# Naming the second tile's experts on GpSimd, with VectorE marking only the places

## The chip, the cores and the metric

The kernel runs on one core of a Trainium2 chip. The metric is the device time of one execution in microseconds (us). A core has TensorE (matmuls, PE in the profile), VectorE (DVE), ScalarE (ACT), GpSimd (POOL) and SyncE (SP, which issues plain DMAs), and 16 DMA engines. GpSimd issues the indirect DMAs (gathers) of this kernel.

## The reference

One step of a decoder layer for 512 prompt tokens and 64 sample tokens (8 sequences of 8). The layer is a Mamba-2 branch and a sparse-attention branch merged into the residual, and then PEER, a retrieval over 128 x 128 = 16384 experts of one neuron each. The change touches only PEER, of which this is the core:

```python
q = (h @ peer_wq).reshape(n, PEER_HEADS, 2, PEER_HALF)              # 8 heads, 2 halves
s = jnp.einsum('nhcd,hckd->nhck', q, peer_sub_keys)
top_s, top_i = lax.top_k(s, 16)                                     # per half
cand_s = (top_s[:, :, 0, :, None] + top_s[:, :, 1, None, :]).reshape(n, PEER_HEADS, -1)
cand_i = (top_i[:, :, 0, :, None] * 128 + top_i[:, :, 1, None, :]).reshape(n, PEER_HEADS, -1)
best_s, best_pos = lax.top_k(cand_s, 16)
experts = jnp.take_along_axis(cand_i, best_pos, axis=-1)
g = jax.nn.softmax(best_s, axis=-1)
act = jax.nn.gelu(jnp.einsum('nd,nhkd->nhk', h, peer_u[experts]))
return jnp.einsum('nhk,nhkd->nd', g * act, peer_v[experts])
```

Each token thus needs 128 rows of `peer_u` and 128 rows of `peer_v`, each of 1024 floats.

## The kernel before

**Tiles and groups.** The 576 tokens are five tiles: four of 128 prompt tokens and one of 64 sample tokens. Tokens stand on the partitions. Tiles 0 and 1 pass through all stages of the layer first (group a), then tiles 2, 3 and 4 (group b). Within a group the stages are norm, conv, ssd, zgate, bs (gate and project the Mamba branch), kv, qk, cmp_prompt, attn_prompt, the merge, out and query. After group b come the stages of the sample tokens and a last stretch that holds PEER alone. Conv, ssd, zgate and bs of a group share one block, without a meeting of the engines between them; from kv on each stage is a block of its own.

**The expert ring.** PEER of the earlier tiles runs under the stages of the later ones. The class `Experts` holds one order of 1152 places, each a gather of one expert row for all tokens of a tile: "u" places (row of `peer_u`, then a dot product with h on VectorE, `dot_u`, line 3768) and "v" places (row of `peer_v`, then a weighted sum in PSUM by TensorE, `sum_v`, line 3671, four v places at a time). Places 0 to 155 are all u, 0 to 127 of tile 0 and from 128 on of tile 1. From place 156 on, four u of tile 1 alternate with four v of tile 0. GpSimd issues the gathers (line 3604) into a ring of 14 rooms. The gather of a place waits until the room's earlier user is done: for place p of the first 156 that is the dot of place p - 14.

**Hooks.** Each stage of group b has a number of hooks and a share of places: conv has 60 places in 24 hooks (places 0 to 59), ssd 28 in 16 (60 to 87), zgate 56 in 17 (88 to 143), bs 46 in 16 (144 to 189), kv 22 (190 to 211), qk 30 in 10 (212 to 241), cmp_prompt 10 in 4 (242 to 251), attn_prompt 100. At each hook an engine does the steps that lie at the hook's places, in its own instruction order, between the instructions of the stage. On GpSimd a hook first issues every gather whose room was freed at a place before the hook's first (`gather_until`), and then does the hook's own steps. The places set the order within an engine; only semaphores tie the engines together.

**Ranks between dots.** Tiles 1 and 3 are "looped": their scores lie in DRAM, and the ranks of each of the 8 heads are taken between dots of the tile before (`lay_out`, lines 3442 to 3450). For tile 1 `rank_place(0, 9 * h + step)` is `20 + 30 * h + step`. So for head h VectorE takes the top 16 of the two halves at place 21 + 30 h (`rank_scores`, `rank_halves`), the top 16 of their 256 sums at 24 + 30 h (`rank_sums`), and names the experts at 27 + 30 h (`name_head`, which calls `name_experts`, lines 3063 to 3080); ScalarE turns the names into gather indices at step 9, which is place 50 + 30 h (`index_head`). The places of naming are 27 and 57 (conv), 87 (ssd), 117 (zgate), 147 and 177 (bs), 207 (kv) and 237 (qk). The first gather that needs head h's indices is the one of tile 1's row 16 h, whose place is 128 for head 0 and later for the others.

**Naming.** The position of each winner among the 256 sums is split in two 4-bit numbers; each is compared with 0 to 15 (`k.hit`, 128 x 2 x 16 x 16, line 3072), the hits are multiplied by the indices of the half's top 16 (`k.at` made floats in `k.atf`, line 3076), summed (line 3078, `k.pick`), and put together as 128 * first + second (line 3079, `k.expert`). The functions `mark_places` (line 1799: the part on VectorE up to the comparison) and `name_marked` (line 1812: the rest, written for GpSimd) are there before the change; stage_query of both groups uses them for tiles 0 and 2. GpSimd has no reduction along the free axis here, so `name_marked` halves the 16 hits four times by adding (line 1822).

**Around it.** In conv VectorE applies three taps for each of 24 channel tiles (line 547) and TensorE projects them (line 363); ScalarE copies the projection out and makes the silu (fill, lines 479 to 496, ahead of the taps; silu, lines 509 and 511, behind them; ScalarE's hook f stands before its fill of channel tile f). In ssd GpSimd itself makes two products per unit (lines 643 and 653), and VectorE weighs the decay matrix with a PSUM operand (line 808). In zgate VectorE makes one product per channel tile (line 968, `zb_prod`); TensorE's first gate of bs (line 1023) waits for the last of them and for the silu. VectorE's products of bs (lines 1078, 1080) wait for a reciprocal that rests on a sum over all channel tiles (line 914); TensorE's gate(2) waits for the first of these.

Of the kernel before, what the change touches and what calls it, by code (L numbers as in the profile page):

```python
# [14 lines left out]
P = 128  # L15
# [29 lines left out]
TOPK = 16  # L45
SCALE = HD ** -0.5
PH = 8
# [1751 lines left out]
def mark_places(v, own, k, hit):  # L1799


    v.tensor_scalar(k.half[:, 0], k.pos[:], 4, None, ALU.logical_shift_right)
    own(v.tensor_scalar(k.half[:, 1], k.pos[:], TOPK - 1, None, ALU.bitwise_and))
    own(v.tensor_copy(k.halff[:], k.half[:]))
    for c in range(2):
        one = k.halff[:, c].rearrange("p (i a) -> p i a", a=1).broadcast_to([P, TOPK, TOPK])
        io = k.iotaf[:].rearrange("p (a j) -> p a j", a=1).broadcast_to([P, TOPK, TOPK])
        last = v.tensor_tensor(hit[:, c], one, io, ALU.is_equal)  # L1808
    return last


def name_marked(gp, own, k, h, at, hit, atf, pick):


    own(gp.tensor_copy(atf[:], at))  # L1815
    for c in range(2):
        where = atf[:, c].rearrange("p (a j) -> p a j", a=1).broadcast_to([P, TOPK, TOPK])
        last = gp.tensor_tensor(hit[:, c], hit[:, c], where, ALU.mult)
    own(last)
    half = TOPK // 2  # L1820
    while half:
        own(gp.tensor_tensor(hit[:, :, :, 0:half], hit[:, :, :, 0:half], hit[:, :, :, half:2 * half], ALU.add))
        half //= 2
    own(gp.tensor_scalar(pick[:], hit[:, 0, :, 0], float(PKEYS), None, ALU.mult))
    return gp.tensor_tensor(k.expert[:, h, :], pick[:], hit[:, 1, :, 0], ALU.add)
# [1207 lines left out]
def top16(v, own, values, tops, ats):  # L3033

    n = len(values)
    for e in range(2):
        part = slice(8 * e, 8 * e + 8)
        for j in range(n):
            last = v.max(tops[j][:, part], values[j])  # L3039
        own(last)  # L3040
        for j in range(n):
            last = v.max_index(ats[j][:, part], tops[j][:, part], values[j])
        own(last)
        if e == 0:
            for j in range(n):
                last = v.match_replace(out=values[j], in_to_replace=tops[j][:, part], in_values=values[j], imm_value=NEG)
            own(last)


def rank_halves(v, own, k, scores):  # L3050

    top16(v, own, scores, [k.top[:, c] for c in range(2)], [k.at[:, c] for c in range(2)])
# [282 lines left out]
class Experts:  # L3335
# [12 lines left out]
    def __init__(self, nc, k, ctx, looped):  # L3348
        self.nc, self.k, self.looped = nc, k, looped
        before = [k.share[n] for n in ("norm", "conv", "ssd", "zgate", "bs", "kv", "qk", "cmp_prompt")]  # L3350
        self.spread = sum(before), sum(before) + k.share["attn_prompt"]
        sb = lambda n, s, d=F32: ctx.enter_context(nc.sbuf_tensor("e_" + n, s, d))
        sem = lambda n: ctx.enter_context(nc.semaphore("e_" + n))
        self.ring = sb("ring", [P, self.NR, D])
        self.rooms = [self.ring[:, i, :] for i in range(self.NR)]
        self.h = sb("h", [P, 2, D])
        self.x1, self.row = sb("x1", [P, D]), sb("row", [P, D])
        self.idx, self.named, self.rw = sb("idx", [P, 2, P], U32), sb("named", [P, 2, P]), sb("rw", [P, 2, P])
        self.idxT, self.wT = sb("idxT", [P, 2, P], U32), sb("wT", [P, 2, P])
        self.dot, self.wn = sb("dot", [P, 2, P]), sb("wn", [P, P])  # L3360
        self.wz = sb("wz", [P, 32 * (WRING + 1)])
        self.ss = sb("ss", [P, 2])
        self.mean, self.root, self.rstd = (sb(n, [P, 1]) for n in ("mean", "root", "rstd"))
        self.s = sb("s", [P, 2, 2, PKEYS])
        self.fold = self.s[:, 0, 0, 0:NS]
        self.ring_in = [sem(f"ring_in{i}") for i in range(self.NR + sum(self.MORE.values()))]
        self.h_in = sem("h_in")
        self.s_in = [sem(f"s_in{i}") for i in range(2)]
        (self.row_in, self.x1_in, self.y_out, self.staged, self.dotted, self.gelud, self.weighed, self.turned,
         self.routed_v, self.filled, self.summed, self.added, self.squared, self.averaged, self.rooted, self.scaled,  # L3370
         self.y_done, self.own_s, self.ranked, self.shifted, self.exped, self.routed, self.half_squared) = (
            sem(n) for n in ("row_in", "x1_in", "y_out", "staged", "dotted", "gelud", "weighed", "turned", "routed_v",
                             "filled", "summed", "added", "squared", "averaged", "rooted", "scaled", "y_done", "own",
                             "ranked", "shifted", "exped", "routed",
                             "half_squared"))
        self.first_named = sem("first_named")
        self.head_named, self.head_indexed = sem("head_named"), sem("head_indexed")
        self.own = Link(nc.vector, self.own_s)
        self.lay_out()
        self.ahead = 0  # L3380
        self.open, self.done = 0, 0
        self.at = dict(pe=0, dve=0, act=0, pool=0)
        self.gathered = 0
        self.hooks, self.tokens, self.seen = 0, 0, None

    def lay_out(self):
# [42 lines left out]
        def put(name, place, step):  # L3429
            steps[name].setdefault(place, []).append(step)  # L3430

        squares = {}
        for t in range(TILES):
            last = self.u_at[P * t + self.ups(t) - 1]
            put("act", last + 1, lambda t=t: self.gelu(t))
            put("dve", last + 2, lambda t=t: self.weigh(t))
            put("pe", last + 3, lambda t=t: self.turn(t))
            put("act", last + 4, lambda t=t: self.stage_v(t))
            assert self.v_at[P * t] > last + self.NR + 8
            if t + 1 in self.looped:  # L3440
                for h in range(PH):
                    at = lambda step: self.rank_place(t, 9 * h + step)
                    load = self.rank_place(t, h - 10) if h < 2 else self.rank_place(t, 9 * (h - 2) + 8)
                    put("pool", load, lambda t=t, h=h: self.load_scores(t + 1, h))
                    put("dve", at(1), lambda t=t, h=h: self.rank_scores(t + 1, h))
                    put("dve", at(4), lambda t=t, h=h: rank_sums(self.nc.vector, self.own, self.k, h))
                    put("dve", at(7), lambda t=t, h=h: self.name_head(h))
                    put("act", at(9), lambda t=t, h=h: self.index_head(t + 1, h))
                    assert at(9) < self.u_at[P * (t + 1) + TOPK * h]
                put("dve", self.rank_place(t, 72), lambda t=t: self.shift_all())  # L3450
                put("act", self.rank_place(t, 73), lambda t=t: self.exp_best(t + 1))
                put("dve", self.rank_place(t, 77), lambda t=t: self.share_all(t + 1))
                put("act", self.rank_place(t, 84), lambda t=t: self.stage_routes(t + 1))
            end = self.v_at[P * t + self.ups(t) - 4]
            put("dve", end + 1, lambda t=t: self.add(t))
            put("act", end + 3, lambda t=t: self.square(t))
            squares[t] = end + 3
            put("dve", end + 4, lambda t=t: self.average(t))
            put("act", end + 5, lambda t=t: self.take_root(t))
            put("dve", end + 6, lambda t=t: self.scale(t))  # L3460
            put("pool", end + 24, lambda t=t: self.store_y(t))
            if t + 1 < TILES:
                put("pool", end + 48, lambda t=t: self.load_x1(t + 1))
# [320 lines left out]
    def rank_scores(self, tile, h):  # L3784
        dve = self.nc.vector
        count = self.looped.index(tile) * PH + h
        dve.wait_ge(self.s_in[count % 2], 16 * (count // 2 + 1))
        if h == 0:
            dve.wait_ge(self.staged, tile)
        rank_halves(dve, self.own, self.k, [self.s[:, count % 2, c, :] for c in range(2)])  # L3790
        dve.sem_inc(self.ranked, 1)

    def name_head(self, h):
        dve = self.nc.vector
        name_experts(dve, self.own, self.k, h)
        dve.sem_inc(self.head_named, 1)

    def shift_all(self):
        shift_best(self.nc.vector, self.own, self.k).then_inc(self.shifted, 1)
# [452 lines left out]
```

## Time and profile before

| | us |
|---|---|
| median of 3 runs | 2736.73 |
| lowest, highest | 2732.43, 2754.67 |
| profiled execution, its own time | 2731.78 |
| its span in the trace | 2729.8 |
| VectorE busy | 1461.5 |
| GpSimd busy | 1470.2 |
| TensorE busy | 2032.0 |

The page gives the busy time of each engine, the span in 40 slices, the DMA queues, the chain that ended last and the costliest groups of instructions. A group's last part is the idle time of its engine just before these instructions, and who ended it. The timeline lists instructions in order with start, length, engine, line, operation and tiles, and in brackets the idle time before them.

### The profile page before, as it was taken

The numbers are of one execution on the slowest core, as the hardware profiler recorded it, in microseconds if no ns is written. First come the engines' busy times: TensorE is split into PE (matmuls) and PEld (weight loads), VectorE is DVE, ScalarE is ACT, GpSimd is POOL, SyncE is SP. The second block draws the span as 40 slices with busy tenths as digits, with TensorE's granted clock in tenths as the row PEclk, the third lists the DMA queues.
The fourth block names the chain that finished last, engine by engine and source line by source line (L and its number), as shares of the span: only waits on it lengthen the run. The fifth ranks groups of instructions, "written<-read, shape, count | busy, mean of one in ns | idle before, by whom it ended". The sixth has DMA issues, their size and how long they took to land. (4 is left out here: it accounts for less than half of the span.)

```text
span 2729.8 us, 31629 instructions
## 1 busy us (share of the span) xinstructions
PE 2032.0 (74%) x10995; PEld 1292.5 (47%) x10995; DVE 1461.5 (54%) x3506; ACT 673.7 (25%) x2035; POOL 1470.2 (54%) x1493
## 2 busy tenths in 40 slices
PE   7999989987977889998989946765366766645044
PEld 6788875656655656654444623333144443111010
DVE  3331013326898976457641559778876665106910
ACT  4441016313547320015540112321011110001000
POOL 1120000006456666556654777777877777557775
PEclk9999989988997899989989967876589897778577
DMA  5314455344896899988889979999999999999998
GB/s 181 108 63 139 138 193 202 136 171 162 303 346 196 307 408 376 339 333 332 333 320 403 357 247 380 411 393 343 400 375 411 412 410 389 401 397 404 409 409 320
DMA packets 209780, 843.32 MB, mean 309 GB/s; under 512 B 25752, under 2 KB 32728, under 8 KB 190104
## 3 DMA queue, kind: packets, MB, share of 16 engines
q0 software_dynamic: 170912, 644.95, 61.9%
q1 hardware_dynamic: 38712, 196.36, 19.3%
q8 instruction: 89, 1.46, 0.2%
q14 instruction: 67, 0.55, 0.1%
HBM read 821.80 MB, written 23.54 MB: 310 GB/s over the span
## 5 line engine op out<-in xcount | busy, mean ns | idle before, releaser
L3604 POOL DMA_INDIRECT e_ring<-in_peer_u,e_idx x523 | 611.3, 1169 | 299.5 <-DVE e_dot L3768 143.0
L3768 DVE CUSTOM_DVE_ANT_0 e_ring<-e_ring,e_h 128x1024 f32<-128x1024 f32 x523 | 635.6, 1251 | 64.7 <-PEq L1156 22.0
L3604 POOL DMA_INDIRECT e_ring<-in_peer_v,e_idxT x487 | 506.1, 1039 | 256.5 <-issue 134.5
L3671 PE MATMUL ps<-e_ring,e_wz 128*32 128x512 f32 x1948 | 322.3, 712 | 259.7 <-DMA e_ring<-in_peer_v,e_idxT 146.0
L3671 PEld LDWEIGHTS ps<-e_ring,e_wz 128*32 128x32 f32 x1948 | 67.4, 122 | 416.6 <-issue 412.5
L363 PE MATMUL ps<-hT_ahead,wb 128*128 128x320 f32 x384 | 110.9, 443 | 0.3 <-DMA wb<-in_weights 0.3
L363 PEld LDWEIGHTS ps<-hT_ahead,wb 128*128 128x128 f32 x384 | 73.1, 195 | 29.6 <-issue 2.9
L1815 POOL CAST ra_atf<-ra_at 128x32 f32<-128x32 uint32 x8 | 1.7, 211 | 150.5 <-DVE ra_hit L1808 150.5
L3812 DVE TENSOR_TENSOR e_x<-e_x,ps 128x512 f32<-128x512 f32 x10 | 6.4, 684 | 139.0 <-PE ps L3671 139.0
L1180 POOL MEMSET inda<- 128x256 f32 x1 | 0.3, 311 | 147.7 <-POOLq L4071 147.7
L3671 PE MATMUL ps<-ring_pair,e_wz 128*32 128x512 f32 x152 | 62.7, 730 | 15.6 <-DMA e_ring<-in_peer_v,e_idxT 10.2
L642 POOL TENSOR_TENSOR sa_xdt<-xnata,dt 128x512 f32<-128x512 f32 x8 | 8.3, 1042 | 114.3 <-ACT hT_ahead L509 98.4
L547 DVE SCALAR_TENSOR_TENSOR ca_acc<-ca_in,vcol,ca_acc 128x256 f32<-128x256 f32 x72 | 34.9, 485 | 60.1 <-ACT ca_acc L492 58.4
L1648 DVE TENSOR_REDUCE apb_nmax<-ps 128x2 f32<-128x768 f32 (+1 forms) x32 | 34.9, 1090 | 47.4 <-PE ps L1540 47.4
L894 PE MATMUL ps<-hT_ahead,wb 128*128 128x320 f32 x192 | 56.1, 447 | 0.0
L2980 DVE COPY as_pT<-ps 128x512 f32<-128x512 f32 x40 | 27.3, 690 | 52.5 <-PE ps L2849 52.3
L547 DVE SCALAR_TENSOR_TENSOR cb_acc<-cb_in,vcol,cb_acc 128x344 f32<-128x344 f32 x72 | 41.7, 579 | 24.6 <-ACT cb_acc L492 22.9
L2173 PE MATMUL ps<-ss_bsel,ss_xde 64*128 64x512 f32 x64 | 39.6, 700 | 19.2 <-POOL ss_bsel L2145 9.4
L3671 PE MATMUL ps<-ring_more,e_wz 128*32 128x512 f32 x76 | 45.8, 737 | 7.9 <-DMA e_ring<-in_peer_v,e_idxT 7.9
L363 PE MATMUL ps<-hTa,e_ring 128*128 128x256 f32 x224 | 50.7, 380 | 0.0
L3039 DVE MAX8 top<-sq_s 128x8 f32<-128x128 f32 x16 | 3.9, 285 | 86.5 <-ACT sq_s L3290 86.1
L3604 POOL DMA_INDIRECT ring_pair<-in_peer_v,e_idxT x38 | 40.1, 1055 | 16.7 <-issue 10.7
(778 smaller groups left out, 4623.1 us busy)
## 6 DMA issues: line engine op xcount, KB each, us to landing
wb<-in_weights SPq DMA_DIRECT2D x65, 1024.0 KB, 7.4
e_ring<-in_weights SPq DMA_DIRECT2D x36, 1024.0 KB, 4.9
wb<-in_late_weights SPq DMA_DIRECT2D x6, 2048.0 KB, 10.6
room<-in_late_weights SPq DMA_DIRECT2D x6, 2048.0 KB, 15.4
h<-in_weights SPq DMA_DIRECT2D x10, 1024.0 KB, 8.5
xs<-in_weights SPq DMA_DIRECT2D x9, 1024.0 KB, 8.1
e_ring<-in_peer_u,e_idx POOLq DMA_INDIRECT x523, 8.7
e_ring<-in_peer_v,e_idxT POOLq DMA_INDIRECT x487, 11.4
```

Of the source, the lines that this page charges most:

```text
L363: last = nc.tensor.matmul(k.ps[:, f % 2, 0:N], w[:, kk, c:c + P], k.hT[:, kk, 0:N], start=(kk == 0), stop=(kk == KD - 1))
L547: last = v.scalar_tensor_tensor(out=dst, in0=src, scalar=wc, in1=dst, op0=ALU.mult, op1=ALU.add)
L642: gp.tensor_tensor(v3(xdt), x3, by_head(k.dt[:, t0 + c, hs], P), ALU.mult).then_inc(xdt_done, 1)
L894: last = mm(k.ps[:, f % 2, 0:N], w[:, kk, :], k.hT[:, kk, 0:N], start=(kk == 0), stop=(kk == KD - 1))
L1648: v.tensor_reduce(nmax[:, 2 * d:2 * d + 2], k.ps[:, 0:2, 0:width(d)], AX.X, ALU.max, negate=True).then_inc(maxed, 1)
L2173: mm(k.ps[:, 2 + q % 2, :], xde[:, f * P:f * P + P], bsel[:, j % 2, seqs(i), :].rearrange("p b n -> p (b n)"), start=True, stop=True).then ...
L2980: v.tensor_copy(pT[:, 4 * i:4 * i + 4, :], k.ps[:, n % 2, :].rearrange("p (q c) -> p q c", q=4)).then_inc(p_copied, 1)
L3039: last = v.max(tops[j][:, part], values[j])
L3604: nc.gpsimd.indirect_dma_start(out=self.room(place), out_offset=None, in_=k.peer_u if kind == "u" else k.peer_v, in_offset=off).then_inc(s ...
L3671: last = nc.tensor.matmul(k.ps[32 * b:32 * b + 32, self.SUMS + i, :], self.wz[:, at:at + 32], self.room(self.v_at[n])[:, 512 * i:512 * i + ...
L3768: v.tensor_tensor_reduce(uu, uu, self.h[:, tile % 2, :], 1.0, 0.0, ALU.mult, ALU.add, self.dot[:, tile % 2, t:t + 1]).then_inc(self.dotted, 1)
L3812: last = v.tensor_tensor(self.x1[:, c], self.x1[:, c], k.ps[:, self.SUMS + i, :], ALU.add)
```

## The change

Only the heads of tile 1 (t == 0 in `lay_out`) change. VectorE does `mark_head` in the place of `name_head`: the first three small operations and the two comparisons. GpSimd does `name_on_pool` eight places later: it waits for the mark and runs `name_marked`. ScalarE's `index_head` moves from place 50 + 30 h to place 41 + 30 h, and it waits for the naming (`head_named`), as before. VectorE's `rank_scores` of the next head (and of tile 3's first head) waits for GpSimd's naming of the one before, since it overwrites `k.at`. Tile 3 is as it was.

```diff
+        self.head_marked, self.pool_s = sem("head_marked"), sem("pool")
+        self.own_pool = Link(nc.gpsimd, self.pool_s)
...
-                    put("dve", at(7), lambda t=t, h=h: self.name_head(h))
-                    put("act", at(9), lambda t=t, h=h: self.index_head(t + 1, h))
-                    assert at(9) < self.u_at[P * (t + 1) + TOPK * h]
+                    if t == 0:
+                        put("dve", at(7), lambda h=h: self.mark_head(h))
+                        put("pool", at(7) + 8, lambda h=h: self.name_on_pool(h))
+                        named = at(7) + 14
+                    else:
+                        put("dve", at(7), lambda h=h: self.name_head(h))
+                        named = at(9)
+                    put("act", named, lambda t=t, h=h: self.index_head(t + 1, h))
...
         if h == 0:
             dve.wait_ge(self.staged, tile)
+        if count and count <= PH:
+            dve.wait_ge(self.head_named, count)
...
+    def mark_head(self, h):
+        mark_places(self.nc.vector, self.own, self.k, self.k.hit).then_inc(self.head_marked, 1)
+
+    def name_on_pool(self, h):
+        k, pool = self.k, self.nc.gpsimd
+        pool.wait_ge(self.head_marked, h + 1)
+        name_marked(pool, self.own_pool, k, h, k.at[:], k.hit, k.atf, k.pick[:, 0]).then_inc(self.head_named, 1)
```

The function that it newly calls on GpSimd:

```python
def name_marked(gp, own, k, h, at, hit, atf, pick):
    own(gp.tensor_copy(atf[:], at))
    for c in range(2):
        where = atf[:, c].rearrange("p (a j) -> p a j", a=1).broadcast_to([P, TOPK, TOPK])
        last = gp.tensor_tensor(hit[:, c], hit[:, c], where, ALU.mult)
    own(last)
    half = TOPK // 2
    while half:
        own(gp.tensor_tensor(hit[:, :, :, 0:half], hit[:, :, :, 0:half], hit[:, :, :, half:2 * half], ALU.add))
        half //= 2
    own(gp.tensor_scalar(pick[:], hit[:, 0, :, 0], float(PKEYS), None, ALU.mult))
    return gp.tensor_tensor(k.expert[:, h, :], pick[:], hit[:, 1, :, 0], ALU.add)
```

## Rows read from the trace of the kernel before

**Rows 1.** The page, first part: busy time, share of the span, instructions.
```profile
PE 2032.0 (74%) x10995; PEld 1292.5 (47%) x10995; DVE 1461.5 (54%) x3506; ACT 673.7 (25%) x2035; POOL 1470.2 (54%) x1493
```
**Rows 2.** Stretches in conv, zgate, at the end: us, PE, PEld, DVE, ACT, POOL, PEclk, DMA.
```profile
750.00:800.00 50.00, 45.43 (x180) 32.14 (x180) 48.90 (x93) 25.21 (x111) 31.31 (x27) 0.97 0.94 347
...
950.00:1000.00 50.00, 44.10 (x185) 29.83 (x184) 39.96 (x84) 15.31 (x41) 38.92 (x32) 0.97 1.02 404
...
2600.00:2700.00 100.00, 51.93 (x308) 11.82 (x308) 3.05 (x6) 4.13 (x13) 76.20 (x83) 0.81 1.03 409
```
**Rows 3.** TensorE's idle times (timeline; the fourth is a group of 1000 to 1050).
```profile
820.15 0.80 PE L690 MATMUL ps<-mTb 128*128 128x128 f32 x2 [9.52 <-ACT BCs L511]
...
975.88 0.67 PE L3655 MATMUL ps<-ident,e_named 128*128 128x128 f32 x2 [5.02 <-DVE e_wn L3781]
...
993.49 4.54 PE L1023 MATMUL ps<-hT_ahead,wb 128*128 128x320 f32 x16 [0.88 <-ACT zs L949]
...
L1023 PE MATMUL ps<-hT_ahead,h 128*128 128x320 f32 x32 | 11.1, 509 | 12.1 <-DVE mTb L1080 12.1
...
1218.01 0.47 PE L1377 MATMUL ps<-ident,cpb_s 128*128 128x128 f32 x1 [2.97 <-DVE cpb_s L1449]
```
**Rows 4.** Timeline of VectorE: head 0 of tile 1 is named.
```profile
754.60 0.17 DVE L3065 CAST atf<-at 128x32 f32<-128x32 uint32 x1
...
755.28 0.76 DVE L3072 TENSOR_TENSOR hit<-halff,iotaf 128x256 f32<-128x256 f32 x2
...
757.95 1.23 DVE L3768 CUSTOM_DVE_ANT_0 e_ring<-e_ring,e_h 128x1024 f32<-128x1024 f32 x1 [0.19 <-DVE expert L3079]
```
**Rows 5.** Timeline of GpSimd: one head named there, in group a's stage_query.
```profile
610.85 0.21 POOL L1815 CAST ra_atf<-ra_at 128x32 f32<-128x32 uint32 x1 [135.40 <-DVE ra_hit L1808]
611.15 1.41 POOL L1818 TENSOR_TENSOR ra_hit<-ra_hit,ra_atf 128x256 f32<-128x256 f32 x2
...
612.64 1.94 POOL L1822 TENSOR_TENSOR ra_hit<-ra_hit 128x256 f32<-128x256 f32 x4
...
614.67 0.32 POOL L1824 TENSOR_SCALAR ra_pick<-ra_hit 128x16 f32<-128x16 f32 x1
...
615.07 0.23 POOL L1825 TENSOR_TENSOR expert<-ra_pick,ra_hit 128x16 f32<-128x16 f32 x1
```
**Rows 6.** Timeline, VectorE and GpSimd side by side in ssd.
```profile
857.12 1.20 POOL L643 TENSOR_TENSOR sb_dx<-xnatb,dskip_row 128x512 f32<-128x512 f32 x1
...
857.34 2.05 DVE L3768 CUSTOM_DVE_ANT_0 e_ring<-e_ring,e_h 128x1024 f32<-128x1024 f32 x1
...
858.27 2.02 POOL L653 TENSOR_TENSOR h<-h,cdec 128x512 f32<-128x512 f32 x1
...
859.32 0.68 DVE L808 TENSOR_TENSOR zs<-zs,ps 128x512 f32<-128x512 f32 x1
```
**Rows 7.** Timeline of conv: a dot, ScalarE's fill of tile 16, its taps.
```profile
773.52 1.22 DVE L3768 CUSTOM_DVE_ANT_0 e_ring<-e_ring,e_h 128x1024 f32<-128x1024 f32 x1
...
775.38 0.37 ACT L479 COPY cb_in<-ps 128x256 f32<-128x256 f32 x1 [1.73 <-PE ps L363]
...
779.81 1.83 DVE L547 SCALAR_TENSOR_TENSOR cb_acc<-cb_in,vcol,cb_acc 128x344 f32<-128x344 f32 x3
```
**Rows 8.** Timeline of zgate: gathers of places 108 and 138, their dots, the last zb_prod.
```profile
923.14 1.99 POOL L3604 DMA_INDIRECT e_ring<-in_peer_u,e_idx  x1 [0.30 <-issue]
...
939.47 1.22 DVE L3768 CUSTOM_DVE_ANT_0 e_ring<-e_ring,e_h 128x1024 f32<-128x1024 f32 x1
...
975.58 1.05 POOL L3604 DMA_INDIRECT e_ring<-in_peer_u,e_idx  x1 [0.30 <-issue]
...
989.92 1.22 DVE L3768 CUSTOM_DVE_ANT_0 e_ring<-e_ring,e_h 128x1024 f32<-128x1024 f32 x1
...
992.97 0.42 DVE L968 TENSOR_TENSOR zb_prod<-ps,zb_z 128x256 f32<-128x256 f32 x1 [0.67 <-ACT zs L949]
```
**Rows 9.** The page, DMA issues: the last figure is the median from issue to landing.
```profile
e_ring<-in_peer_u,e_idx POOLq DMA_INDIRECT x523, 8.7
```

More of the change, by code:

```diff
@@ L3446, in lay_out @@
                     put("dve", at(4), lambda t=t, h=h: rank_sums(self.nc.vector, self.own, self.k, h))
-                    put("dve", at(7), lambda t=t, h=h: self.name_head(h))
-                    put("act", at(9), lambda t=t, h=h: self.index_head(t + 1, h))
-                    assert at(9) < self.u_at[P * (t + 1) + TOPK * h]
+                    if t == 0:
[6 more added lines that the diff above has]
+                    put("act", named, lambda t=t, h=h: self.index_head(t + 1, h))
+                    assert named < self.u_at[P * (t + 1) + TOPK * h]
                 put("dve", self.rank_place(t, 72), lambda t=t: self.shift_all())
```

## The prediction

> **What bounds the kernel now.** I read the page first [rows 1]: no engine is near full over the span (TensorE 74%, VectorE and GpSimd 54% each), so a sum of busy times decides nothing; each stretch has its own bound. The busy times by stretch [rows 2] say which. In conv VectorE is busy for 48.90 of 50 us and TensorE for 45.43: VectorE sets the pace, or is level with it. In the second half of zgate the DMA share is 1.02, and GpSimd's 38.92 us of work are its gathers. In the last stretch the DMA share is 1.03 and VectorE does 3 us of 100, so a lighter VectorE buys nothing there by itself. Then I went through TensorE's idle times in the stages over which tile 1's eight heads are ranked, about 700 to 1230 us [rows 3]. Only five places matter to this change: 9.52 us at 820 (the last silu of conv, behind VectorE's taps), 5.02 us at 976 (the turn of tile 0's weights, behind the last of its 128 dots), 0.88 us at 993 (the first gate of bs, behind the last zb_prod), 12.1 us in 1000 to 1050 (gate(2) of bs, behind a run of VectorE work that begins when the channel sum is done), and 2.97 us at 1218 (cmp_prompt, behind small VectorE operations). Where TensorE waits for nobody, VectorE's time is free.
>
> **What leaves VectorE.** Head 0's naming begins at 754.60 and the next dot starts at 757.95 [rows 4]: 3.35 us. What stays, up to the two comparisons, ends at 755.28 + 0.76 = 756.04; without the cast of about 0.09 us, and as instructions of VectorE follow each other some 0.08 us ahead of the shown end, the next dot could start at about 755.87. That is 2.1 us off VectorE for each head, 8 x 2.1 = 16.8 us in all. It is worth something only at a head whose naming lies ahead of one of the waits above.
>
> **What comes to GpSimd.** The same function runs in stage_query [rows 5]: 0.21 + 1.41 + 1.94 + 0.32 + 0.23 = 4.1 us busy (I take 3.9, since 1.41 and 1.94 hold six pieces with their small gaps), and from 610.85 to 615.30, 4.45 us, end to end. It is nine instructions: a cast, two products, four additions, a scaling, an addition. Over eight heads that is 8 x 4.45 = 36 us of GpSimd's stream, if nothing gets in the way.
>
> **What gets in the way.** In ssd, GpSimd's own products run beside dots [rows 6]. The dot at 857.34 takes 2.05 us in place of the 1.22 or 1.23 of an undisturbed one: it stands until GpSimd's product of 857.12 is over (858.32) and then needs its 1.1. GpSimd's next product, begun at 858.27, takes 2.02 for the same 128 x 512 elements as the 1.20 of 857.12: it stands until the dot is done. VectorE's product of 859.32, which has one operand in PSUM, keeps its 0.68 beside it. So a dot and a GpSimd elementwise instruction take turns, in both directions. Two consequences. First, each GpSimd instruction of the naming stands in the way of whatever two-operand instruction VectorE wants to run: up to 3.9 us a head added to VectorE, against 2.1 removed. Second, GpSimd's chain of nine gets up to eight or nine dots between its links: 4.4 + 8 x 1.15 = 13.6 us at the longest, 4.4 at the shortest. I take 10 to 12 where VectorE is full (the case of the rows shown) and 4 to 6 where it is mostly idle.
>
> The Trainium skill (SBUF — State Buffer, section "Who interferes with whom") says the same as a rule: a VectorE instruction with two SBUF inputs contends with a GpSimd instruction that reads SBUF, the second to issue blocks until the first is through, and one with at most one SBUF input does not contend. By this rule all nine instructions block, and conv's taps would too; the trace agrees for dots and for the PSUM operand, and shows no tap beside GpSimd.
>
> **The sum, head by head.**
>
> Head 0 (mark at place 27, GpSimd at 35, ScalarE at 41, all conv). ScalarE now asks for the names at place 41, hook 16, just before its fill of channel tile 16; so far it asked nine places later, and the names were 23 places old. GpSimd reaches place 35 once the dot of place 34 is done, at about 773.1. Between that and the taps of tile 16, at 779.81, lie VectorE's dot of 773.52, three taps and three more dots [rows 7]: 4 x 1.15 + 3 x 0.58 = 6.3 us. (A tap reads two tensors in SBUF, as a dot does; no row shows one beside GpSimd, and I take the dot's as the nearest. If taps don't take turns, this term is 1.7 smaller.) The chain then ends at 773.1 + 4.4 + 6.3 = 783.8; the fill of 775.38 starts there, takes 1.3, and the taps start at 785.2, 5.4 us late. Less the 2.1 saved: +3.3 us. As conv ends on VectorE (9.52 us), nothing takes it back. Bounds: -2.1 (names arrive before ScalarE asks, no turns) to +5.4.
>
> Head 1 (mark 57, end of conv; GpSimd 65, ssd). The mark saves 2.1 in front of the first weighing of ssd, where ScalarE's exponential is about as late: I take -1.0. The chain falls where VectorE waits for ScalarE: 0. Bounds -2.1 and +3.9.
>
> Heads 2 and 3 (marks 87, 117; GpSimd 95, 125, both zgate). Here GpSimd has no idle time but the 0.30 us between issues. By counting gathers, place 108 is issued at 923.14 and dotted at 939.47, place 138 at 975.58 and 989.92 [rows 8]. With 8.7 us to landing [rows 9] the slack is 7.6 and 5.6 us. Head 2's chain goes in just ahead of 923.14, head 3's just ahead of 975.58, for GpSimd's hook takes first what was freed before places 94 and 124. With chains of 11 us place 138 is issued at 986.6, lands at 995.3, and is followed by place 139's dot and the zb_prod of 992.97: 995.3 + 2.3 = 997.6, 4.6 us late; bs' first gate waits for it. Head 2's share: 3.9 us of turns, of which 1.2 go into idle moments and 2.1 are paid back by head 3's shorter naming, some 0.6 left, and up to 2 us of missed landing. Together +6. Bounds: -2.1 (only the 5.02 us wait gets shorter) to +23 (below).
>
> Head 4 (mark 147). VectorE is the only thing between the channel sum (about 1003.6) and gate(2), and the naming is in that run: -2.1 in full, against a wait of 12.1. GpSimd's chain (place 155) comes after, where VectorE is idle for ten us at a time: 0. Bounds -2.1 and +2.
>
> Head 5 (marks 177, GpSimd 185): TensorE waits for nobody: 0, bounds 0 and +2. Head 6 (207, 215, kv and qk): the mark saves nothing; the chain delays gathers whose sums have 5 to 9 us of slack: +1, bounds 0 and +5. Head 7 (237; 245 in cmp_prompt): GpSimd reaches it at once, since v places need no dot, at about 1214, beside the small operations behind which TensorE stands for 2.97 us: +2.5, bounds 0 and +4.
>
> Sum: 3.3 - 1.0 + 6 - 2.1 + 0 + 1 + 2.5 = +9.7 us. The profiled execution took 2731.78 us, so it would take 2741.5; the median of the runs shown is 4.95 above it, so 2746.4, and I say **2746 us**. The rest of the kernel keeps its length, because places, not the clock, tie the ring to the stages.
>
> **Rivals.**
> (A) *VectorE's relief counts and the turns don't.* Speaks for it: searches and PSUM products keep their length beside GpSimd, and a chain of 4.45 us [rows 5] is shorter than the slack of 5.6 [rows 8]. Then heads 0, 1, 3 and 4 give 2.1 + 1.0 + 2.1 + 2.1 = 7.3: 2729 us. It decides if the chain takes under 6 us in conv and zgate. Against it: the 2.05 and 2.02 of rows 6.
> (B) *Gathers starve in zgate.* GpSimd issues back to back there and the DMA share is 1.02 [rows 2], so issue time that is lost isn't made up: two chains of 13.6, less 5.6 of slack, is 22, with +1 for the last dot: +23 in place of +6, 2763 us. For it: no idle time between issues. Against it: the slack is there twice, and TensorE ran ahead of VectorE.
> (C) *Nothing of it reaches the end*, as the last stretch hangs on DMA (1.03): 2737 us. Against it: its gathers wait for freed rooms, hence for the stages.
> (D) *The work does not move as said*: a wait on `head_named` in VectorE's next `rank_scores` or in ScalarE holds them for the whole chain at every head. VectorE's wait is 24 places after the mark, 16 places after GpSimd's naming, so only ScalarE's is near, and that is in the forecast for head 0. A further head with it costs about 5: 2751 us.
>
> **How the numbers follow.** Forecast (with D as its upper variant) 0.45, A 0.22, B 0.15, C 0.18. Runs of the kernel before differ by 22 us, and about 1% (27 us) is what a measurement of this kernel can tell from no change; all cases but a stronger B are inside it. Faster by over 1% would take more than the whole 16.8 us: 0.02. Slower by over 1%, to over 2764, needs B with a third chain uncovered: 0.05. Within: 0.93. The range runs from below A to just above B, 2723 to 2766; the forecast's own is 2738 to 2754.
>
> **What would show it.** In the profile after: VectorE loses 8 x 2.1 us in the lines 3065 to 3079, and the mean of the dots near 930, 776 and 980 us rises above 1.22. GpSimd's nine instructions take more than 5 us busy (their waits for turns counted) at heads 0, 2 and 3, under 5 at 4 and 5. TensorE shows a wait of about 5 us for ScalarE in conv near 785, the wait of 5.02 stays or grows by 1 to 2, the one of 0.88 grows to about 5, and that of 12.1 shrinks by 2. The forecast is wrong if dots keep 1.22 beside GpSimd's naming, if the fill of tile 16 isn't late, or if no wait for a landing or for zb_prod appears at the end of zgate.

## The result, and the profile after

The changed kernel takes 2761.88 us (median of 16 runs, 2753.04 to 2770.5), the kernel before 2740.18 beside it (16 runs, 2728.83 to 2755.22). The ratio is 1.0071 with a 95% interval of 1.0051 to 1.009: slower, by about 19.5 us of 2740 (the medians differ by 21.7), which is 0.7%. The profiled execution took 2747.91 us, less than any of those 16 runs, so its rows place the loss, and the ratios size it.

The page after, first part, as [rows 1] of before:

```profile
PE 2038.1 (74%) x10995; PEld 1298.5 (47%) x10995; DVE 1445.6 (53%) x3466; ACT 674.0 (25%) x2035; POOL 1513.9 (55%) x1565
```

VectorE loses 15.9 us of work (16.8 foretold), GpSimd gains 43.7 in 72 instructions (8 x 9), 5.5 a head where it took 4.1 busy in [rows 5].

GpSimd's naming of heads 0, 2 and 3 in the timeline after, with the gather that ends each stretch:

```profile
769.94 0.82 POOL L1815 CAST atf<-at 128x32 f32<-128x32 uint32 x1
...
778.73 0.23 POOL L1825 TENSOR_TENSOR expert<-pick,hit 128x16 f32<-128x16 f32 x1
...
922.08 0.40 POOL L1815 CAST atf<-at 128x32 f32<-128x32 uint32 x1
922.56 3.25 POOL L1818 TENSOR_TENSOR hit<-hit,atf 128x256 f32<-128x256 f32 x2
925.89 4.54 POOL L1822 TENSOR_TENSOR hit<-hit 128x256 f32<-128x256 f32 x4
...
932.89 1.82 POOL L3612 DMA_INDIRECT e_ring<-in_peer_u,e_idx  x1 [0.16 <-issue]
...
982.09 0.40 POOL L1815 CAST atf<-at 128x32 f32<-128x32 uint32 x1
982.58 1.41 POOL L1818 TENSOR_TENSOR hit<-hit,atf 128x256 f32<-128x256 f32 x2
984.06 1.95 POOL L1822 TENSOR_TENSOR hit<-hit 128x256 f32<-128x256 f32 x4
...
986.83 1.03 POOL L3612 DMA_INDIRECT e_ring<-in_peer_u,e_idx  x1 [0.15 <-issue]
```

Heads 0 and 2 take 9.0 and 10.7 us from end to end, since VectorE is full beside them; head 3 takes 4.6, because VectorE stands (4.91 us ahead of its product of 987.35) while it runs. VectorE stands there because ScalarE does, and ScalarE stands for this very naming:

```profile
986.71 0.20 ACT L3729 CAST e_idx<-expert 128x16 uint32<-128x16 f32 x1 [8.51 <-POOL expert L1825]
987.35 0.42 DVE L968 TENSOR_TENSOR zb_prod<-ps,zb_z 128x256 f32<-128x256 f32 x1 [4.91 <-ACT zs L949]
```

In all three chains nothing is gathered meanwhile.

VectorE beside heads 0 and 2, timeline after:

```profile
771.78 2.94 DVE L547 SCALAR_TENSOR_TENSOR cb_acc<-cb_in,vcol,cb_acc 128x344 f32<-128x344 f32 x3
774.64 1.47 DVE L3776 CUSTOM_DVE_ANT_0 e_ring<-e_ring,e_h 128x1024 f32<-128x1024 f32 x1
...
925.15 1.74 DVE L3776 CUSTOM_DVE_ANT_0 e_ring<-e_ring,e_h 128x1024 f32<-128x1024 f32 x1
926.82 1.73 DVE L3776 CUSTOM_DVE_ANT_0 e_ring<-e_ring,e_h 128x1024 f32<-128x1024 f32 x1
```

Dots take up to 1.74 us in place of 1.22, and three taps 2.94 in place of the 1.83 of [rows 7]: taps take turns with GpSimd as well, which no row of before showed.

The stretches of zgate and after it (us, PE, PEld, DVE, ACT, POOL, PEclk, DMA share, GB/s), first before, then after:

```profile
925.00:950.00 25.00, 25.00 (x106) 17.37 (x105) 23.43 (x53) 6.27 (x22) 20.43 (x16) 1.00 1.02 414
975.00:1000.00 25.00, 23.24 (x96) 15.57 (x97) 15.52 (x30) 8.42 (x23) 18.19 (x17) 0.93 1.01 398
1025.00:1050.00 25.00, 19.91 (x82) 14.02 (x83) 15.19 (x30) 1.00 (x4) 20.43 (x16) 0.82 0.89 311
```
```profile
925.00:950.00 25.00, 25.00 (x105) 17.39 (x104) 21.20 (x49) 6.21 (x21) 21.00 (x19) 1.00 0.85 319
975.00:1000.00 25.00, 21.87 (x82) 15.01 (x82) 15.48 (x31) 8.91 (x24) 20.59 (x23) 0.86 0.88 306
1025.00:1050.00 25.00, 12.16 (x35) 6.22 (x36) 15.56 (x29) 0.50 (x2) 21.20 (x21) 0.66 1.02 407
```

In the two stretches that hold the chains the DMA share falls from 1.02 and 1.01 to 0.85 and 0.88. That is (414 - 319) + (398 - 306) = 187 GB/s less over 25 us, 4.7 MB not moved, which at some 410 GB/s takes 11.4 us to move later. It is moved later: 1025:1050 goes from 0.89 to 1.02, and there TensorE loses 7.75 us of 25. GpSimd can't make it good by issuing faster: its quickest gathers, from 997.79 on, start 1.24 us apart, and one brings 128 x 1024 floats, 0.52 MB, so at best some 420 GB/s are asked for (an estimate from these rows), about what the DMA moves anyway.

TensorE's waits after, in order of time (those of before are [rows 3]; the 6.54 had no counterpart there):

```profile
781.32 0.87 PE L379 MATMUL ps<-ident,cb_out 128*128 128x128 f32 x3 [5.93 <-ACT cb_out L511]
...
822.26 0.80 PE L690 MATMUL ps<-mTb 128*128 128x128 f32 x2 [7.47 <-ACT BCs L511]
...
976.43 0.80 PE L3663 MATMUL ps<-ident,e_named 128*128 128x128 f32 x2 [5.82 <-DVE e_wn L3789]
...
995.88 4.54 PE L1023 MATMUL ps<-hT_ahead,wb 128*128 128x320 f32 x16 [1.70 <-issue]
...
1031.30 5.14 PE L1023 MATMUL ps<-hT_ahead,h 128*128 128x320 f32 x9 [9.86 <-DVE mTb L1080]
...
1044.98 3.64 PE L3679 MATMUL ps<-e_ring,e_wz 128*32 128x512 f32 x16 [6.54 <-DMA e_ring<-in_peer_v,e_idxT]
```

To place the loss I paired the two kernels' matmuls one by one and subtracted their starts. By matmuls that ran before at the time named, the shift is -2.9 us at 762, +4.5 at 783, -0.7 at 835, -0.6 at 970, +2.4 at 993, +1.2 at 1031, then +8.8 at 1036.6 and +11.0 at 1040, where it stays until 1150; +13.8 at 1222 and +16.1 at the end. So zgate itself ends almost on time, and the largest step stands at the first weighted sum of `peer_v` rows, in bs. Its four gathers were issued from 1024.36 to 1029.51, hardly later than before (1021.97 to 1029.11); what is late is their landing. The one of 1024.36 landed at 1041.01, 16.7 us after its issue, where before the one of 1026.82 landed at 1033.30, after 6.5. They stand behind a row of late u gathers: before, GpSimd had worked off its queue and stood 7.35 us ahead of a gather at 1005.42; after, it issues one behind the other until 1010. The sum also runs at half speed (3.64 us): TensorE had stood 9.86 and 6.54 us just before, and its mean granted clock in the stretch is 0.66 of 2.4 GHz, a mix of the two levels.

### The profile page after: what moved, and what is told of

The parts are those of the page before. It is cut to its first block and busy times, and to the rows that moved or that the text cites. A ratio compares the mean times of both kernels' runs of the same rounds, so it can differ in the third digit from the quotient of the medians.

```text
span 2745.9 us, 31660 instructions
## 1 busy us (share of the span) xinstructions
PE 2038.1 (74%) x10995; PEld 1298.5 (47%) x10995; DVE 1445.6 (53%) x3466; ACT 674.0 (25%) x2035; POOL 1513.9 (55%) x1565
## 5 line engine op out<-in xcount | busy, mean ns | idle before, releaser
L753 ACT ACTIVATE zs<-ps,nacum 128x128 f32<-128x128 f32 x128 | 36.7, 375 | 46.2 <-PE ps L681 46.0
L3776 DVE DVE_READ_ACCUMULATOR2_ANT e_dot<- 128x1 f32 x576 | 47.5, 83 | 0.0
## 6 DMA issues: line engine op xcount, KB each, us to landing
wb<-in_late_weights SPq DMA_DIRECT2D x6, 2048.0 KB, 10.8
```

Of the source, the lines that this page charges most:

```text
L753: last = a.activation(MT[:, q % 4, j, :], k.ps[:, 1, j * P:j * P + P], ACT.Exp, bias=k.nacum[:, t0 + c, hh:hh + 1])
L3776: v.tensor_tensor_reduce(uu, uu, self.h[:, tile % 2, :], 1.0, 0.0, ALU.mult, ALU.add, self.dot[:, tile % 2, t:t + 1]).then_inc(self.dotted, 1)
```

## The experiments

My theory after this reading (theory 1 below): GpSimd cannot do anything else in zgate without the gathers being late, and the DMA pays that back at the first v sum; ScalarE's early question for head 0's names is a second, small cost; the relief of VectorE is worth some us. Rivals: the loss hangs on the turns between VectorE and GpSimd, on the waits (ScalarE's), or on each head alike. "+x us" below is the ratio times 2740.

| kernel | GpSimd's own work in zgate, us | transfers missing there, us | wait for v rows, us | shift at 1040, us | its step from 960 to 1040, us | ratio to before (95%) | + us |
|---|---|---|---|---|---|---|---|
| the change | 10.7 + 4.6 | 11.4 | 6.54 | +11.0 | +11.7 | 1.0071 (1.0051 to 1.009) | 19.5 |
| a1, heads 2, 3 on VectorE | 0 | 1.9 | 2.33 | +4.1 | +1.1 | 1.0027 (1.0001 to 1.0053) | 7.4 |
| a2, only 2, 3 on GpSimd | 10.7 + 4.6 | 11.8 | 6.87 | +12.9 | +12.3 | 1.0039 (1.0017 to 1.006) | 10.7 |
| a3, index at the old place | 10.7 + 7.4 | 13.1 | 4.44 | +10.8 | +12.2 | 1.0056 (1.003 to 1.0082) | 15.3 |
| a4, marks only | 0 | 0.7 | 3.75 | -1.8 | -1.2 | 0.9978 (0.9959 to 0.9997) | -6.0 |
| b1, GpSimd repeats | 11.0 + 7.2 | 11.8 | 2.51 | +18.0 | +14.0 | 1.0091 (1.006 to 1.0122) | 24.9 |
| b2, GpSimd fills | 4.2 + 4.1 | 3.3 | 3.21 | +6.9 | +5.7 | 1.0039 (1.0017 to 1.0062) | 10.7 |
| b3, only head 3 | 7.5 | 5.6 | 4.88 | +8.7 | +6.3 | 1.0022 (1.0005 to 1.004) | 6.0 |
| c1, all but 2, 3, index at the old place | 0 | 1.7 | 2.92 | +1.0 | +1.7 | 1.001 (0.9987 to 1.0032) | 2.7 |
| d1, only head 3, after the gathers | 0 | -0.9 | 1.09 | -2.6 | -0.4 | 1.0005 (0.9983 to 1.0026) | 1.4 |
| d2, only 2, 3, both moved | 0 (6.8 at its start) | 2.0 | 2.18 | +2.5 | +1.5 | 1.0028 (1.0007 to 1.005) | 7.7 |

The third column is the GB/s lost against before in 925:950 and 975:1000, times 25 us, at 410 GB/s. The shift is of one profiled execution each, and is read at 1040 because beyond 1600 such shifts scatter by 5 to 10 us. At 700, where no edit has acted yet, the shifts already lie between -0.9 and +2.7. The step from 960 to 1040 leaves that out, and it is the column to read: it follows the transfers missing to within 2.4 us in all eleven kernels. The wait for v rows alone does not measure the debt. It is 2.3 to 3.8 us in a1, a4 and c1 too, where GpSimd does nothing of its own in zgate: a TensorE that comes early waits for the same rows. In a4 the lead of 6.5 us at 1031 shrinks to 1.8 there.

### Which heads (a1, a2)

```diff
+    ON_POOL = (0, 1, 4, 5, 6, 7)        # a2: (2, 3)
...
-                    if t == 0:
+                    if t == 0 and h in self.ON_POOL:
                         put("dve", at(7), lambda h=h: self.mark_head(h))
...
```

> The changed kernel with heads 2 and 3 (the two whose chains fall in zgate) named on VectorE again; the other six stay on GpSimd. Theory 1 (gathers that GpSimd does not issue during the two chains in zgate leave the DMA engines idle, and the debt is paid at the first weighted sum of v rows near 1045 us): the wait of 6.5 us at that sum goes, and the kernel stands only 2 to 8 us above the one before (ratio 1.001 to 1.003) in place of some 19. Theory 2 (each chain costs about the same by its turns with VectorE): a quarter of the loss goes, about 14 us are left (1.005). Theory 3 (ScalarE's earlier wait for the names): most stays, as head 0 and the others keep it.

> Only heads 2 and 3 are named on GpSimd, six on VectorE as before. Theory 1: at least 10 of the 19 us are back, and TensorE waits 4 us or more for the v rows at the first sum (ratio 1.004 or more). Theory 2: 3 to 6 us (1.001 to 1.002). Theory 3: about 2 us.

The parts add up: 7.4 + 10.7 = 18.1 us against 19.5 for the whole. With heads 2 and 3 back on VectorE the DMA share is 1.01 and 0.99 in the two stretches and the shift grows by only 3.3 us at 1036; with only these two on GpSimd both are there as in the whole change:

```profile
1047.33 3.64 PE L3680 MATMUL ps<-e_ring,e_wz 128*32 128x512 f32 x16 [6.87 <-DMA e_ring<-in_peer_v,e_idxT]
```

### ScalarE's question (a3, c1)

```diff
-                        named = at(7) + 14
+                        named = at(9)
```

c1 has this edit and a1's heads.

> The changed kernel with one edit: ScalarE asks for a head's names at its old place (50 + 30 h) and not at 41 + 30 h. My forecast put 2 to 3 us of head 0's loss on that wait. Theory 3: 5 us or more come back, the jump of TensorE's schedule by 9 us at 780 us shrinks by half. Theories 1 and 2: 0 to 3 us come back (ratio 1.005 to 1.007).

> Heads 0, 1, 4, 5, 6 and 7 on GpSimd, 2 and 3 on VectorE, and ScalarE's indices at their old place. Both costs that the earlier runs showed are gone (heads 2 and 3's missing issues, and head 0's early index), so if these two are all there is, the time is a1's +7.1 less the 5.6 that the old place saved there: 0 to +2.5 us, ratio 1.000 to 1.001, no wait for ScalarE near 784 over 3 us and none for v rows over 3. Rival (a third cost, in heads 4 to 7 or in the relief itself, which moves stages by making VectorE early): the time stays at +4 to +8 us as in a1.

ScalarE's wait in the changed kernel is plain: the names end at 778.96, and the fill of tile 16 starts behind them.

```profile
778.99 0.20 ACT L3729 CAST e_idx<-expert 128x16 uint32<-128x16 f32 x1 [8.24 <-POOL expert L1825]
779.10 0.37 ACT L479 COPY cb_in<-ps 128x256 f32<-128x256 f32 x1
```

With the index at its old place the 5.93 us of TensorE at 781 are gone (the shift at 783 is -1.6 and -0.9 in place of +4.5). The totals fall by 4.1 us (the change against a3) and by 4.7 (a1 against c1). Each difference alone is within its interval, but the two agree; 4.1 lies between what the theories had foretold for a3 (0 to 3, or 5 and more). c1 is near the 0 to +2.5 foretold, +2.7 us and not to be told from before: no third cost of size shows in heads 0, 1 and 4 to 7.

The same question also holds ScalarE in zgate: 3.92 us at head 2 and 8.51 at head 3, in the change and in a2, and 7.77 in b3. Is the loss of bs made by this wait rather than by the missing gathers? In a3 ScalarE has neither wait, and the step from 960 to 1040 is 12.2 us against 11.7. But VectorE, which now doesn't stand, makes head 3's chain 7.4 us long in place of 4.6, so a3 alone does not settle it. b2 below helps: its ScalarE does not wait either.

### The relief alone (a4)

```diff
-                        put("pool", at(7) + 8, lambda h=h: self.name_on_pool(h))
-                        named = at(7) + 14
+                        named = at(9)
...
```

VectorE marks (and its mark now stands for the naming in the semaphores), nobody names tile 1, and tile 1's rows are those of the names that tile 0 left: this kernel leaves work out.

> VectorE marks the places of tile 1's eight heads and nobody names the experts: the names of tile 0 stay in place and are used for tile 1 (left out: the last five operations of the naming, 8 times). It gives what the relief of VectorE alone is worth, 16.8 us of its time. All theories: 4 to 8 us faster than before (ratio 0.997 to 0.9985). If relief is worth nothing: 1.000. If VectorE were the bound throughout: 0.994.

It is 6.0 us faster (0.8 to 11.2). That is all that VectorE's 16.8 us are worth here, and a bound for every version that keeps the marks on VectorE.

### Issue time alone (b1, b2)

VectorE names everything as before, and GpSimd is given idle work in the naming's place: in b1 the nine instructions once more, on data that nobody uses afterwards; in b2 nine fills that read nothing. ScalarE's index is at its old place. It and VectorE's next ranks wait for the idle work as they do for the names in the change, but ScalarE came late enough never to stand for it.

```diff
-                        put("dve", at(7), lambda h=h: self.mark_head(h))
-                        put("pool", at(7) + 8, lambda h=h: self.name_on_pool(h))
-                        named = at(7) + 14
+                        put("dve", at(7), lambda h=h: self.name_head(h))
+                        put("pool", at(7) + 8, lambda h=h: self.extra_on_pool(h))
+                        named = at(9)
...
+    EXTRA = [512] * 5 + [256] * 3 + [16]        # b2
+        for i, width in enumerate(self.EXTRA):
+            last = gp.memset(hit[:, 0:width], 0.0)
...
```

> VectorE names all heads of the second tile as in the kernel before; GpSimd then runs the same nine instructions once more over the marks, whose results are not used (added work, nothing is left out); the index follows at its old place, behind them. Theory 1 (while GpSimd works in the zgate stage it issues no gathers, and the missing issue time comes back at the first sum over v rows): the DMA share falls to 0.8 to 0.9 in the stretches 925:950 and 975:1000, TensorE waits 4 to 7 us for v rows near 1045, and since VectorE is not relieved the time is 6 us worse than in a3 (index at the old place): +18 to +24 us against the kernel before, ratio 1.006 to 1.009. Rival, that the loss comes from the turns (the naming's chain being later on GpSimd than on VectorE, so that VectorE and ScalarE wait): the turns are here too and a little later still, so the total alone does not tell, but the DMA shares would stay at 1.0 and the waits would be for GpSimd and ScalarE at heads 2 and 3.

> As the kernel with the repeat, but GpSimd's nine instructions only fill bytes that nobody reads (five of 512, three of 256, one of 16 elements; added work, nothing left out). Theory 1: only the time counts in which GpSimd issues nothing; if the nine fills take 4 to 6 us in place of 10.6 and 4.6 in zgate, the wait for v rows near 1045 is 2 to 4 us and the time +6 to +14 us over the kernel before. Rival (what the instructions read and how the two engines hold each other up sets the loss, not the missing issues): fills take nothing from the gathers, the time is within 3 us of before.

The fills tell most. They read nothing, dots and taps beside them keep their length (1.22, and 1.79 for three taps), ScalarE doesn't wait, and still the kernel is 10.7 us slower (the median of 8 runs is 7.4 above before's). The nine fills of head 2 and the first gather behind them, and a dot of VectorE beside them:

```profile
927.48 4.15 POOL L3825 MEMSET hit<- 128x512 f32 x9
931.77 0.94 POOL L3612 DMA_INDIRECT e_ring<-in_peer_u,e_idx  x1
```
```profile
928.08 1.22 DVE L3778 CUSTOM_DVE_ANT_0 e_ring<-e_ring,e_h 128x1024 f32<-128x1024 f32 x1
```

The rival that the turns, or ScalarE's wait, are needed for a loss is out. By the step, the fills in zgate cost 5.7 us by 1040. They do not cost evenly: with head 2's fills the share of 925:950 is still 1.01 (409 GB/s against 414), and only head 3's take it down in 975:1000, to 0.93 (349 against 398). Why a stop of 4.15 us is taken in once and not the next time was not tested, nor where b2's loss beyond 1040 comes from; its six other heads have fills too. Turns matter through the length that they give the chain: the repeat, at 18.2 us in zgate, costs 24.9 us (the medians differ by 19.1), the fills, at 8.3, cost 7 to 11. Against the forecast b1's wait for v rows is only 2.51 us: its DMA shares are 0.84 and 0.82, and u rows were late first (VectorE waits 2.64 and 1.72 us for them near 1001); TensorE's shift is +12.8 at 993 already.

### Where the chain stands (b3, d1, d2)

b3 has head 3 alone on GpSimd at its place, d1 the same head 15 places later, behind the last gather before GpSimd's idle time. d2 has heads 2 and 3, head 3 as in d1 and head 2 seven places earlier. ScalarE's index stands two places behind the chain in d1 and d2, so it moved as well: 11 places later for head 3, 11 earlier for d2's head 2.

```diff
-                        put("pool", at(7) + 8, lambda h=h: self.name_on_pool(h))
-                        named = at(7) + 14
+                        put("pool", at(7) + 23, lambda h=h: self.name_on_pool(h))
+                        named = at(7) + 25
...
```

> Only head 3 is named by GpSimd, the rest by VectorE as in the kernel before. Theory 1: head 3's 4.6 us of nine instructions lie in the middle of zgate's gathers, so a good third of what heads 2 and 3 cost together (10.9 us over before in the median): +3 to +6 us, a wait for v rows near 1045 of 2 to 5 us, and the DMA share lower in 975:1000 alone. Rival (head 2's 10.6 us chain makes all the loss, as GpSimd catches up by then): head 3 alone is at 0 to +2 us and there is no wait for v rows beyond 1 us.

> As the kernel with only head 3 on GpSimd, but its nine instructions stand 15 places later, behind the last gather that GpSimd issues before its idle time of 7.35 us near 1000. Theory 1 (only issue time taken from gathers that are due costs anything): the DMA share in 975:1000 goes back to 0.97 or more, the wait for v rows near 1040 is gone or under 3 us, and what is left is VectorE's relief of one head: -3 to +1 us against the kernel before, 3 to 5 us better than the unmoved one. Rival (any chain on GpSimd in this stretch costs, through VectorE being held up by it or by head 4's turn that now waits for it): it stays at +3 us or more.

> Only heads 2 and 3 on GpSimd, head 3's nine instructions behind the zgate gathers as in the other kernel of this pair, head 2's seven places earlier, right behind its marks at 907, in the 3 to 4 us that GpSimd waits between the last scan chunks. Theory 1: at the old places the pair cost 10.9 us (median) for 15.2 us of missing issues; now head 3's cost nothing and of head 2's (6 to 10 us) 3 to 4 lie in a wait, so 3 to 7 us of issue time are missing: +1 to +5 us against the kernel before, less than half of 10.9. Rival (the loss is per head named, wherever it stands): +9 to +11 us again.

The stretch 975:1000 of b3, and then of d1:

```profile
975.00:1000.00 25.00, 20.81 (x81) 14.24 (x82) 16.02 (x29) 8.46 (x23) 20.92 (x22) 0.93 0.86 306
```
```profile
975.00:1000.00 25.00, 24.12 (x103) 16.21 (x103) 11.85 (x24) 6.10 (x17) 18.99 (x21) 0.98 1.02 413
```

The first v sum of b3, and then of d1 (timeline of TensorE):

```profile
1043.86 3.27 PE L3680 MATMUL ps<-e_ring,e_wz 128*32 128x512 f32 x16 [4.88 <-DMA e_ring<-in_peer_v,e_idxT]
```
```profile
1033.93 1.92 PE L3680 MATMUL ps<-e_ring,e_wz 128*32 128x512 f32 x16 [1.09 <-DMA e_ring<-in_peer_v,e_idxT]
```

The same nine instructions for the same head take 7.5 us between gathers and 4.4 behind them. Between gathers the DMA share is 0.86, and the sum starts 9.9 us later; 4.6 of these the two executions differ by at 960 already, before head 3's chain, so the steps are the fair comparison, +6.3 and -0.4. ScalarE stands for the names in both, 7.77 us in b3 and 8.18 in d1, there at the very end of zgate. The totals go from +6.0, which is told from no change, to +1.4, which is not; their intervals overlap.

d2 goes from a2's +10.7 to +7.7, less of a gain than foretold (+1 to +5 were to be left). At 1040 its shift is only +2.5, in the range, but its median is 7.2 above before's. Head 2's chain still takes 6.8 us there and holds up the gathers of zgate's start, and ScalarE, asking earlier, stands for it at the head of its work of zgate, which before began at 914.87:

```profile
918.16 0.20 ACT L3731 CAST e_idx<-expert 128x16 uint32<-128x16 f32 x1 [8.63 <-POOL expert L1825]
```

Over that place TensorE's shift goes from -0.2 to +1.0. So d2 is no clean test of the place of head 2's chain. Where the rest of its loss comes from, behind 1040, was not settled.

No version tried beats the kernel before beyond the measurement, a4 aside, which leaves the naming out.

## Why the prediction was right or wrong

The time foretold was 2746 us, +9.7 over before. Measured is 2761.88, +19.5 by the ratio. That is twice the rise, and outside the forecast's own 2738 to 2754; it lies inside the 2723 to 2766 only because that range was drawn around all the rivals, and it is nearest to rival B's 2763. That nearness is in part luck: before came out 3.5 us slower in these runs, and B had priced heads 2 and 3 at +23, where 10.7 was measured. The sign and the places of most steps were right; the largest term was too small, and part of its mechanism stood among the rivals. The prediction also held a change under 1% to be beyond telling; the interval here is 0.5% to 0.9%.

- **What leaves VectorE.** Right: 15.9 us against 16.8. That it counts only ahead of a wait is right too: a4 gets 6.0 of it. Head 4's -2.1 is seen: the wait of 12.1 ahead of gate(2) is 9.86. In the five kernels that take head 4's naming off VectorE it is 9.05 to 10.65, in the seven others 10.80 to 12.73.
- **Turns.** Right in kind for dots, and for taps. The sizes were an overestimate: dots rose to 1.74 and not to 2.05, and the chain came to 9.0 and 10.7 us at heads 0 and 2, against 10.7 and 11. For head 3 the step failed: VectorE stood, dots near 980 kept 1.23, and the chain took 4.6, not 11. It stood because ScalarE waited 8.51 us for these names. I had counted the early question at head 0 alone; in a3, without it, the chain took 7.4.
- **Head 0.** Right in mechanism: chain from 769.94 to 778.96, the fill behind it, TensorE's wait of 5.93 at 781 (5 near 785 foretold). The sum said +3.3; the index moved back is worth 4.1 and 4.7. The chain began at 769.94, 3 us ahead of the 773.1 foretold. "Nothing takes it back" was not so in the trace: the wait of 9.52 at 820 shrank to 7.47, and the shift goes from +4.5 to -0.7 by 835. What then makes up the 4 us in the totals is not seen in one place.
- **Heads 2 and 3: the step that failed.** I took +6, counting what is late at place 138's dot. Measured +10.7 (4.7 to 16.4). Signs that I had named did not come: the wait of 0.88 for zb_prod was not 5 but 1.70, ended by no late product. Place 138's gather went out at 986.83, as foretold (986.6), but its dot began at 992.59 and not after 995.3: its row took under 5.8 us from issue, where I had taken the median of 8.7. Place 108 went out 9.8 us late and was dotted at 938.99, 0.5 us early. A gather behind a pause landed sooner, so the u rows had more slack than I gave them, and the debt went on in the DMA. I followed it to the last product of zgate and no further. But gathers left out while the DMA share is 1.02 stay owed until the queue runs empty, and before that came the first four v rows, needed at 1036. Rival B had stated this (issue time that is lost isn't made up), with a chance of 0.15 and 2763 us; it used chains of 13.6 and found the slack of the u rows as its place. The 15.2 us of chains, 4.7 MB or 11.4 us of transfers, and the step of 11.7 fit its mechanism with a smaller price and a later place, and the other ten kernels fit it too (table).
- **Heads 6 and 7.** +1 and +2.5 foretold; the shift goes from +11.0 at 1150 to +13.8 at 1222. But 2.0 of these come by 1190, which is head 6's stretch; in a2, a4, b3, d1 and d2, with nothing of these heads on GpSimd, it falls by 1.6 or 1.7 there, in a1, a3 and c1 it moves by -0.3, +0.1 and -0.8. From 1190 to 1222 it grows by 0.8 in the change and by 1.1 to 1.7 in those without head 7 on GpSimd, so head 7's +2.5 is not seen (the wait is 3.44 in place of 2.97). The price was head 6's, some 1 to 4 us.
- **Rivals.** A fell (a4's relief is real, but turns and missing issues are too). C fell: the loss of bs is still there at the end. D holds at more heads than head 0: VectorE's own wait for the names shows nowhere, but ScalarE's stands at heads 2 and 3 as well (3.92 and 8.51 us). What it costs there by itself was not separated, since a3, which lacks it, has a longer chain.

What the parts leave: a1 and a2 make 18.1 of 19.5. c1's 2.7 with 4.1 to 4.7 for the early index and 10.7 for heads 2 and 3 make the same, but from the same runs. Of the 10.7 for heads 2 and 3, the way to bs is shown by the steps. The way of the last 3 to 8 us, between 1222 and the end, cannot be read from one execution of each kernel.

## What to carry to other kernels

Where GpSimd issues gathers back to back and the DMA share is at 1, its stream is the DMA's feed: price work put there at the transfers not issued, and follow the debt past the end of the stage to the first consumer that has no slack, here the first v sum. Ask also who waits for the moved work at its new place; here ScalarE did, at three heads, and was looked at for one. Head 3's nine instructions cost nothing measurable behind the last gather before an idle time of the issuing engine. And relief on an engine with 54% busy is worth only what its waits show: 6 us of 16.8 here.

## What was not expected of the hardware

A fill on GpSimd, which reads nothing, left VectorE's dots alone: 1.22 us beside fills of 4.15, where the naming made them up to 1.74. A gather issued after a pause in the gathers was landed in under 5.8 us (986.83 to the dot of 992.59), one behind a full row took 16.7 (1024.36 to 1041.01). Three taps (scalar, two tensors) beside GpSimd took 2.94 us in place of 1.83. And a wait cost more than its length: behind 9.86 and 6.54 us of standing, the sixteen matmuls of a v sum took 3.64 us at a granted clock of 0.66 in the stretch, against 1.92 in d1, whose first v sum had waited 1.09, where 1025:1050 shows 0.88. It was not the 9.86 by itself: d1 had stood 11.16 us at the same gate.
